# Half of the experts' weight blocks requested from ScalarE's DMA queue instead of SP's

**Profile.** The page is one execution under the profiler, slowest core; times in us unless marked ns, Lnnn a source line. Parts: engine busy times, 40 slices in busy tenths (PEclk is TensorE's granted clock), DMA queues, the critical chain, the costliest instruction groups (busy, mean ns, idle before and its releaser), DMA issues. The chain is left out here.

```text
span 4252.3 us, 57914 instructions
## 1 busy us (share of the span) xinstructions
PE 3989.3 (94%) x21773; PEld 3150.3 (74%) x21773; DVE 3006.9 (71%) x3703; ACT 2299.6 (54%) x2950; POOL 1195.6 (28%) x555
## 2 busy tenths in 40 slices
PE   8999699999999999999799799798989999999999
PEld 7877466666666666665589777677889999988887
DVE  5465588888888888887445533543899777788885
ACT  4442367767677777676344345322338988333332
POOL 2211200000000100000223221422354555657662
PEclk9999799999999999999899899899999999999999
DMA  3231599999999999998423431422356999999995
GB/s 102 81 111 41 217 355 371 363 374 365 369 371 373 375 376 372 367 370 314 132 91 110 138 95 50 163 70 95 107 192 228 344 346 355 362 348 364 366 362 193
DMA packets 294883, 1082.17 MB, mean 254 GB/s; under 512 B 23234, under 2 KB 163778, under 8 KB 246568
## 3 DMA queue, kind: packets, MB, share of 16 engines
q1 hardware_dynamic: 254136, 936.49, 59.1%
q0 software_dynamic: 40560, 143.16, 9.1%
HBM read 1001.57 MB, written 77.97 MB: 254 GB/s over the span
## 5 line engine op out<-in xcount | busy, mean ns | idle before, releaser
L1942 ACT CAST moe_expert_high<-moe_expert_raw 128x2048 fp32r<-128x2048 f32 x570 | 973.7, 1759 | 386.1 <-DMA moe_expert_raw<-in_w_down_blocks 121.2
L1711 DVE TENSOR_TENSOR moe_expert_low<-moe_expert_raw,moe_expert_high 128x2048 fp32r<-128x2048 f32 x380 | 817.6, 2198 | 168.0 <-ACT moe_expert_high L1942 167.2
L3517 ACT CAST peer_high<-peerbuf_table_raw 128x1024 fp32r<-128x1024 f32 x256 | 256.0, 1049 | 427.7 <-PE peer_ps L3500 275.1
L724 POOL TENSOR_TENSOR branches_proj_low<-branches_proj_raw,branches_proj_high 128x2048 fp32r<-128x2048 f32 (+3 forms) x58 | 248.1, 4278 | 648.2 <-ACT branches_proj_high L704 613.1
L1711 DVE TENSOR_TENSOR ffn_expert_low<-moe_expert_raw,moe_expert_high 128x2048 fp32r<-128x2048 f32 (+1 forms) x192 | 362.6, 1929 | 56.8 <-ACT moe_expert_high L1942 56.6
L1829 POOL DMA_INDIRECT scratch_h<-ffn_result,ffn_y_rows x16 | 55.9, 3491 | 1231.2 <-DVE ffn_result L1981 1231.2
L3471 PE MATMUL peer_ps<-peerbuf_hnT_high,peer_high 128*128 128x384 f32 x1024 | 352.9, 345 | 5.2 <-ACT peer_high L3517 5.2
L3472 PE MATMUL peer_ps<-peerbuf_hnT_low,peer_high 128*128 128x384 f32 x1024 | 345.3, 337 | 0.0
L3320 DVE TENSOR_TENSOR peer_low<-peerbuf_table_raw,peer_high 128x1024 fp32r<-128x1024 f32 x185 | 256.1, 1412 | 124.8 <-ACT peer_high L3517 124.7
L1871 PE MATMUL ffn_gate_p<-moe_expert_high,ffn_x_high 128*66 128x512 f32 (+1 forms) x768 | 284.5, 377 | 1.4 <-DVE ffn_x_low L2011 1.4
L1872 PE MATMUL ffn_gate_p<-moe_expert_high,ffn_x_low 128*66 128x512 f32 (+1 forms) x768 | 283.7, 376 | 0.0
(11 more groups left out here) (547 smaller groups left out, 9246.2 us busy)
## 6 DMA issues: line engine op xcount, KB each, us to landing
moe_expert_raw<-in_w_gate_blocks SPq DMA_DIRECT2D x80, 2048.0 KB, 9.8
moe_expert_raw<-in_w_up_blocks SPq DMA_DIRECT2D x80, 2048.0 KB, 9.2
moe_expert_raw<-in_w_down_blocks SPq DMA_DIRECT2D x80, 2048.0 KB, 9.8
peerbuf_table_raw<-in_peer_down_t SPq DMA_DIRECT2D x64, 1024.0 KB, 6.5
peerbuf_table_raw<-in_peer_up_t SPq DMA_DIRECT2D x64, 1024.0 KB, 7.7
branches_proj_raw<-in_w_in SPq DMA_DIRECT2D x36, 1024.0 KB, 5.5
scratch_a<-peer_gelu SPq DMA_DIRECT2D x64, 384.0 KB, 8.4
scratch_g<-peer_spread SPq DMA_DIRECT2D x24, 1024.0 KB, 13.5
```

The source lines that it names most:

```text
L724: pool.tensor_tensor(owner.slot_of(owner.low, at), owner.slot_of(owner.raw, at), owner.slot_of(owner.high, at).bitcast(F32), ALU.subtract) ...
L1711: return engine.tensor_tensor(self.half_of(self.low, q, h), self.half_of(self.raw, q, h), self.half_of(self.high, q, h).bitcast(F32), ALU. ...
L1942: act.copy(half_of(high, q, h), half_of(raw, q, h)).then_inc(high_done, 1)
L3517: act.copy(high[:, q % 2, cols], raw[:, q % PR_RAW, cols]).then_inc(high_done, 1)
```

**Starting point.**

- Time, median of 3 runs: 4253.6 us (4248.88 to 4255.81)
- The profiled execution: 4254.08 us, span 4252.3 us
- Granted TensorE clock over the span: 0.971
- Busy shares of the span: PE 94%, PEld 74%, DVE 71%, ACT 54%, POOL 28%
- Moved by DMA: 1082.17 MB, mean 254 GB/s over the span
- The experts' rounding (line 1942): 570 casts, 973.7 us busy, 1759 ns each
- The experts' requests: 80 + 80 + 80 of 2048 KB and the small ones, all by SP

**Task.**

```python
cap = EC_CAPACITY * n_ // N_EXPERTS                 # 66 tokens an expert
g, idx = lax.top_k(jnp.swapaxes(aff, 1, 2), cap)
xs = jax.vmap(lambda ub, ib: ub[ib])(u, idx)
hid = (jax.nn.silu(jnp.einsum('becd,edf->becf', xs, w_gate))
       * jnp.einsum('becd,edf->becf', xs, w_up))
y = jnp.einsum('becf,efd->becd', hid, w_down) * g[..., None].astype(h.dtype)
return jnp.zeros_like(h).at[jnp.arange(b_)[:, None, None], idx].add(y)
```

**Patch.** Blocks with an even number are no longer requested by SP but by ScalarE, on its own queue. The request for block n stands in ScalarE's program behind the two casts of block n - 2 and ahead of what follows them. It waits for the low part of block n - 3, as SP's request did. Block 0 of the next expert is requested behind block 16. SP goes on with the odd blocks. ScalarE's last expert is written out apart, because no block of a next expert is to be requested there. The first five blocks of the first expert are requested as before.

```diff
--- before.py
+++ after.py
@@ -1767,6 +1767,9 @@
 
             return e * FF_NB + at[(kind, c)] + 1 + FF_RING
 
+        def by_scalar(q):
+            return q % 2 == 0
+
         def turn_slot(c):
 
             return 0 if c == FF_N - 1 else c % 2
@@ -1802,8 +1805,9 @@
             def _(sp):
                 def loads(e, first):
                     for q in range(first, FF_NB):
-                        sp.wait_ge(low_done, (e * FF_NB + q) * 2 + 2)
-                        ring.load(sp, e, q)
+                        if not by_scalar(q):
+                            sp.wait_ge(low_done, (e * FF_NB + q) * 2 + 2)
+                            ring.load(sp, e, q)
 
                 loads(0, FF_RING + FF_AHEAD)
                 with sp.Fori(1, EXPERTS) as e:
@@ -1933,13 +1937,24 @@
                     act.activation(result[:, 0:512], down_p[:CAP, 0:512], ACT.Copy,
                                    scale=slot_gate[:, bass.ds(e, 1)]).then_inc(result_out, 1)
 
-                def expert(e, first=False):
+                def load(e, q, first, final):
+                    n = q + FF_RING - 1
+                    if n >= FF_NB:
+                        if by_scalar(n - FF_NB) and not final:
+                            act.wait_ge(low_done, (e * FF_NB + q - 1) * 2 + 2 + 2 * FF_RING)
+                            ring.load(act, e + 1, n - FF_NB)
+                    elif by_scalar(n) and (not first or n >= FF_RING + FF_AHEAD):
+                        act.wait_ge(low_done, (e * FF_NB + q - 1) * 2 + 2 + 2 * FF_RING)
+                        ring.load(act, e, n)
+
+                def expert(e, first=False, final=False):
                     for q in range(FF_NB):
                         if q >= FF_RING or not first:
                             act.wait_ge(block_used, e * FF_NB + q + 1)
                             act.wait_ge(raw_in[q % FF_RING], (e * per_slot + q // FF_RING) * 16 + 16)
                             for h in range(2):
                                 act.copy(half_of(high, q, h), half_of(raw, q, h)).then_inc(high_done, 1)
+                        load(e, q, first, final)
                         if q == FF_RING - 1 and not first:
                             take_result(e - 1)
                         for step, c in follow_ups(q):
@@ -1965,8 +1980,9 @@
                 take_x(0, 0)
                 take_x(0, 1)
                 expert(0, first=True)
-                with act.Fori(1, EXPERTS) as e:
+                with act.Fori(1, EXPERTS - 1) as e:
                     expert(e)
+                expert(EXPERTS - 1, final=True)
                 take_result(EXPERTS - 1)
 
             @block.vector
```

**Predicted.** PE's own work was taken as the bound, with little slack to the loads. Shared queues cost 2.2 + 1.3 = 3.5 us an expert, 56 over 16 experts: 4254.1 + 56 = 4310 us, range 4246 to 4370.

**Effect.**

| | before | after |
|---|---|---|
| Time, median, runs beside each other | 4251.34 us (4248.88 to 4255.81) | 4302.02 us (4288.09 to 4307.56) |
| The profiled execution | 4254.08 us, span 4252.3 us | 4288.09 us, span 4286.3 us |
| Granted TensorE clock over the span | 0.971 | 0.967 |

A forecast was written before the change was run, and what follows sets the result against it.

The forecast's parts named there:

- What bounds the kernel: Experts' stage: PE's own work is the floor, 93.6 us an expert; little slack to the loads; 14.2 us excess in fourteen.
- the prediction's sign of 33 us: Turn at the expert's end: PE's waits, 19.8 + 13.4 us in fourteen experts, would rise from 33 us by 30 or more.
- ScalarE's request: ScalarE's queue runs ahead of its casts, so even blocks are requested no later than before; change of the request's time 0.
- rival 2: ScalarE's requests wait for its casts, so each pair of blocks takes 2.2 us more than PE's: 4518 us, chance 0.12.
- within 1 us: Sign at ScalarE's requests: they go out within 1 us of the low part's end.
- The added wait and the last expert written out: ScalarE's program: the wait is covered by the two casts, the extra code by waits for landings; both 0.
- Two queues share, and the earlier block lands late: DMA engines: blocks on two queues take halves, the later lands as before, the earlier later; sum 56 us.
- The two terms, 2.2 at the end and 1.3 in the middle: PE loses 2.2 us at the turn through blocks 15 to 17 and 1.3 at block 8, 3.5 an expert.
- elsewhere I take the slack to cover it: Blocks other than those followed at the expert's end and middle: overlaps of the queues cost PE nothing.
- Rival 1: Experts' stage: no change, slack absorbs the halves or blocks are served in the order of asking; 4254 us, chance 0.27.
- Rival 3: DMA engines: two queues lift the rate, blocks land earlier; gain at most 16 us, 4238, chance 0.11.
- The signs: Second queue with half the bytes, landing median up 1 us, turn's waits up 30, experts of 96 to 98 us.

The follow-up runs named there:

- the halves on one queue: Kernel before, SP asking for each half block as soon as its place is free, ScalarE rounding each half as it lands: 4237.71 us against 4251.07, ratio 0.9969.
- the run with the wait alone: Changed kernel, but SP asks for every block; ScalarE keeps the waits and the last expert written out: 4253.54 us, ratio 0.9994.
- the queues exchanged: Changed kernel, but ScalarE asks for the odd blocks and SP for the even ones: 4314.97 us against 4251.68, ratio 1.0140.
- Blocks 0, 2 and 4 alone: Changed kernel, but ScalarE asks only for blocks 0, 2 and 4 of each expert, SP for all later ones: 4272.45 us, ratio 1.0045.
- all but block 16: Changed kernel, but block 16 is requested by SP again, so blocks 15, 16 and 17 stand in one queue: 4299.67 us, ratio 1.0107.
- the blocks in order: Changed kernel, but every block cut in two halves of columns, SP asking for the first, ScalarE for the second: 4272.72 us against 4251.07, ratio 1.0050.
- the same halves on one queue: Kernel before, every block cut in two halves, SP asking for both together and ScalarE waiting for both: 4251.28 us against 4251.73, ratio 1.0003.

**Why the prediction was right, point by point.**

The forecast was 4310 us, slower; the median is 4302.02, inside the range and inside the forecast's own 4289 to 4344. The loss named was 56 us; measured are 50.7, the difference of the medians. The mechanism held, but the sum came out near for reasons that were partly others.

- **What bounds the kernel** held: PE's floor of 93.6 us an expert, which the halves on one queue reach, and little slack to the loads. But the two lanes of the turn's wait (19.8 on PEld, 13.4 on PE) are one wait seen twice. PE's idle time was 13.4 us, and adding the two, as the prediction's sign of 33 us does, counted it double.
- **ScalarE's request** held in the main: it goes out while casts run, and rival 2 (4518 us) is out. The forecast's "within 1 us" is right for 96 of 126. The other 30 stand behind a block that is itself cast late, and go out within 0.24 us of that block's first cast; with all requests on ScalarE's queue such delays cost nothing that shows.
- **The added wait and the last expert written out, both at nothing**: shown by the run with the wait alone (0.9994).
- **Two queues share, and the earlier block lands late**: right, shown by all blocks on ScalarE's queue (no loss), the queues exchanged (1.0140) and the packets, 16 of each queue at block 15's end. The size was off. Block 15 was cast 1.1 us later, not 2.63, and block 16 1.4, not 2.2 (over fourteen experts 1.0 and 1.5). Block 15 shared less than reckoned: in the expert shown, block 16's packets began 1155.32 - 1150.44 = 4.88 us behind block 15's, not 2.27, with an eighth of block 15 left (0.26 of 2.10 MB). And block 17 took about a third of the bytes beside block 16, not half.
- **The two terms, 2.2 at the end and 1.3 in the middle**: this is the step that failed. At the end PE waits 15.1 us more at the turn and 11.8 at block 15, 1.9 an expert, near the 2.2. But at block 8 it waits 2.2 us in fourteen experts, 0.16 an expert and not 1.3: block 8 is cast 12.3 us after its request, 12.0 before, and not 3.0 later. And the end's wait does not need the overlap at the end, for it is there in the run without it (28.4 us at the turn). The prediction let slack cover the rest ("elsewhere I take the slack to cover it"). Blocks 0, 2 and 4 alone cost 0.45%, all but block 16 1.07%. Slack didn't cover it: the time is lost although the blocks on the second queue aren't where PE waits. That the ring carries the lateness to the turn is read from those traces, not shown by a run of its own.
- **A term that was missing**: PE's clock. The half-clock stretches about the longer waits are 14.6 of the 44.3 us. That is 1.0 an expert, in the place of the middle's 1.3. The two overlaps were sized too large and this term left out, so that the sum came out about right, 3.5 us an expert against 44.3 / 14 = 3.2, is luck in part.
- **A second part that was not foreseen**: two queues cost 0.50% (0.37 to 0.64) even with the blocks in order. What is left to the order, about 0.6 of the 1.14%, is the forecast's own mechanism; this is a difference of two runs, not a run.
- **Rival 1** (no change) fell. The interval's lower end, 1.0096, is far from 1. The Trainium skill (DMA: Bandwidth & Descriptors, Issuing engines are not separate DMA queues) says that asking from several engines saves only the time to ask; that nothing is saved beyond it agrees with this trace, that nothing is lost does not follow. The same page (Queues, rings and completion order) has an engine go round between its queues; the trace agrees, with 16 packets of each queue from 1155.3 to 1156.5 us, and the landings moved as that would have it, by about half of what the prediction reckoned.
- **Rival 3** (faster) fell with two queues: the rate in the stretch is 359 GB/s by the DMA view's bytes and time (492.03 MB in 1368.9 us), and 372 in the same way before (484.57 + 7.58 MB in 1324.6 us). Its ceiling of 16 us for landings that come early enough was sound: the halves on one queue gained 13.4.
- **The signs**: the second queue with half the bytes and the experts of 96 to 98 us (mean 1368.90 / 14 = 97.8) came; the turn's wait, both lanes added as the prediction did, rose from 33.2 to 63.3 us, 30.1 more, and on PE's lane alone by 15.1. A median up by 1 us or more did not come: the up blocks that SP asks for land in 8.6 us (the 9.2 of the earlier trace rows has block 8 in it; without that it was 9.0), and block 8 in 12.2 instead of 11.9. Of the down blocks, those by ScalarE land in 11.1 us, where the same blocks took 9.9. Late requests hide in this sign: a block that is asked for late needn't take longer to land.

**What to carry to other kernels.**

Where loads feed a ring whose blocks are used in a fixed order and the DMA engines are busy over 90%, as here, expect no more rate of a second queue (359 GB/s after 372), and expect later blocks to slow down earlier ones: try one queue first, and win time by asking earlier and in smaller pieces. Don't count a block's own slack as cover inside a ring: follow a late block round the ring to the place where nothing is left. When waits at TensorE have grown, look at the granted clock behind them before the sum is closed.

**What was not expected of the hardware.**

- About a wait of PE of 1.6 to 3.1 us the granted clock fell to 0.50 for 3.4 us, once for 6.8 us, and PE got through 9 matmuls in 3.4 us instead of 17 in 3.7. A third of the change's loss is this. Other waits as long weren't followed by it.
- Two hardware queues in flight at once cost 0.50% with the same blocks in the same order, where the same halves on one queue cost nothing (1.0003); their packets took 2% more engine time for the same bytes, in the changed kernel 1%. The cause stays open.
- With packets of both hardware queues in flight, the queues moved packet for packet and not byte for byte: from 1159 to 1162 us 51 packets of block 16, of 16 KB, and 54 of block 17, of 8 KB. The queue with the larger packets got nearly two thirds of the bytes.
